# Hybrid encoder layer on eight cores: summing the squares of the keys' columns on VectorE in place of GpSimd

## The diff under test

Seven adds on GpSimd per half become three on VectorE: 2,048 columns, 1,024, and 512 per half. They begin only when all eight squares of the half are there. ScalarE's first square of half 1 now waits for all three sums of half 0. On VectorE `x_norm(0)` and the sums of half 1 stand ahead of the low parts of q's first weights.

```diff
-            sum_squares(0, 1, KT)          # GpSimd: 7 adds of 128x512 per half
-            sum_squares(1, 1, KT)
             pool.wait_ge(mask_loaded, 16)
-            pool.wait_ge(x_summed, 2 * (KT - 1))
+            pool.wait_ge(w_hi, HIGH_EARLY[0])
...
             def sum_squares(half):         # TensorE
                 acc = fill(("x squares", half))
-                pe.wait_ge(x_summed, (KT - 1) * (half + 1))
+                pe.wait_ge(x_summed, 3 * (half + 1))
...
             def x_square(half, k):         # ScalarE
                 if half:
-                    act.wait_ge(x_summed, max(k, 1))
+                    act.wait_ge(x_summed, 3)
...
-            act.wait_ge(x_summed, 2 * (KT - 1))
+            act.wait_ge(x_summed, 6)
             k_high(0, 0)
...
+            def x_sums(half):              # VectorE
+                dve.wait_ge(x_squared, KT * (half + 1))
+                V.tensor_tensor(XTSQ[0][:], XTSQ[0][:], XTSQ[1][:], ALU.add).then_inc(x_summed, 1)
+                dve.wait_ge(x_summed, 3 * half + 1)
+                V.tensor_tensor(XTSQ[0][:, 0:2, :], XTSQ[0][:, 0:2, :], XTSQ[0][:, 2:4, :], ALU.add).then_inc(x_summed, 1)
+                dve.wait_ge(x_summed, 3 * half + 2)
+                V.tensor_tensor(XRSTD[:, half * HALF:(half + 1) * HALF], XTSQ[0][:, 0, :], XTSQ[0][:, 1, :],
+                                ALU.add).then_inc(x_summed, 1)
...
             split_for("v", 0, 0, ahead=0)
+            x_sums(0)
             for i in range(3):             # bias rows out of PSUM
...
             x_low(1, 0, KT)
+            x_norm(0)
+            x_sums(1)
             split_for("q", 0, 1, ahead=0)
-            x_norm(0)
```

More of the change, by code:

```diff
@@ L814, in windows @@
                                             ALU.add).then_inc(window, 1)
[L816 to L826, removed]
             high_parts(0, HIGH_EARLY[0])
-            sum_squares(0, 1, KT)
-            sum_squares(1, 1, KT)
             pool.wait_ge(mask_loaded, 16)
-            pool.wait_ge(x_summed, 2 * (KT - 1))
+            pool.wait_ge(w_hi, HIGH_EARLY[0])
             nc.gpsimd.memset(MASK[P // 2:P, S - DH:S], NEG * DH ** 0.5).then_inc(mask_set, 1)
```

## What the kernel has to compute

```python
def rmsnorm(x, g):
    y = x * rsqrt(mean(x * x, axis=-1) + EPS)       # per token, over 1,024 channels
    return y * g

xn = rmsnorm(h, norm_mix_g)                          # h = x, (1024 tokens, 1024 channels)
proj = xn @ w_in                                     # pool channels, q, k, v
y_a = multiscale_pool(u, w_group, scale) @ w_a_proj
y_b = diff_attention(q, k, v, rel_bias, lam, ...) @ w_b_proj
h = h + (g_a * y_a + g_b * y_b) @ w_out              # gates from xn
h = h + cross_attention(rmsnorm(h), rmsnorm(mem)) @ w_co
h = h + square(relu(rmsnorm(h) @ w_ff1)) @ w_ff2
return rmsnorm(h, final_norm_g)
```

## The kernel as it stood

| | us |
|---|---|
| median of 3 runs | 559.44 (558.37 to 559.91) |
| profiled execution: time / span of its slowest core | 558.69 / 556.9 |
| spans of the eight cores | 544.1 to 556.9 |
| TensorE busy | 502.3 (90%) |
| VectorE busy | 373.3 (67%) |
| ScalarE busy | 289.7 (52%) |
| GpSimd busy | 106.6 (19%) |

### Profiler output for the unedited kernel

How to read it: one execution, slowest core, us unless ns; L and a number is a source line. 1 busy time by engine, 2 the same in 40 slices (tenths; PEclk the granted TensorE clock), 3 DMA queues, 4 the chain that set the end, 5 groups by cost and what they waited for, 6 DMA issues and landing times.

```text
span 556.9 us, 7276 instructions; the slowest of 8 cores (544.1 to 556.9 us)
## 1 busy us (share of the span) xinstructions
PE 502.3 (90%) x2810; PEld 433.4 (78%) x2810; DVE 373.3 (67%) x457; ACT 289.7 (52%) x435; POOL 106.6 (19%) x73
## 2 busy tenths in 40 slices
PE   0799997999989799897998888999999898999995
PEld 0678876799868798686986788878988776888884
DVE  0749588681486604876048685998978568996984
ACT  1854342331232113543133578866777468998682
POOL 0499434060161501622014000000000000000000
PEclk9998999799999899899999797999999999999998
DMA  6995308230256402442039968999997398999981
GB/s 168 270 287 147 108 4 262 56 134 1 49 178 179 126 0 71 156 133 96 1 49 298 331 200 258 283 312 281 311 354 270 70 387 262 312 288 315 303 326 41
DMA packets 65348, 106.88 MB, mean 192 GB/s; under 512 B 3321, under 2 KB 25210, under 8 KB 65058
## 3 DMA queue, kind: packets, MB, share of 16 engines
q1 hardware_dynamic: 65170, 106.34, 62.0%
q10 hardware_dynamic: 144, 0.09, 0.1%
HBM read 103.75 MB, written 2.66 MB: 191 GB/s over the span
## 4 chain that ended last, share of the span: by engine, by line
PE 63%; DVE 17%; ACT 8%; issue 5%; DMA 2%; SPq 2%; POOL 1%; DVEq 0%; ACTq 0%
PE bank L862 18%; PE bank L863 17%; PE bank L864 17%; DVE w_lo L1585 7%; DMA x_t<-in_x_keys_t 2%; PE transpose_banks L887 2%; ACT w_hi L1244 2%; SPq L704 1%; DVE bank L1660 1%; DVE keys_hi_lo L1699 1%; POOL x_rstd L825 1%; ACT keys_hi_lo L1295 1%; PE transpose_banks L899 1%; PE score_banks L932 1%; DVE scores L1711 1%
## 5 line engine op out<-in xcount | busy, mean ns | idle before, releaser
L1585 DVE TENSOR_TENSOR w_lo<-w_raw,w_hi 128x1024 fp32r<-128x1024 f32 x170 | 212.3, 1290 | 28.8 <-POOL w_hi L792 13.6
L1244 ACT ACTIVATE w_hi<-w_raw 128x1024 fp32r<-128x1024 f32 x128 | 127.6, 1051 | 20.6 <-DMA w_raw<-in_w_ff 7.8
L862 PE MATMUL bank<-w_hi,x_t_hi 128*128 128x256 f32 (+1 forms) x288 | 87.8, 305 | 8.4 <-DVE w_lo L1585 8.2
L864 PE MATMUL bank<-w_hi,x_t_lo 128*128 128x256 f32 (+1 forms) x288 | 85.6, 297 | 0.0
L863 PE MATMUL bank<-w_lo,x_t_hi 128*128 128x256 f32 (+1 forms) x288 | 85.6, 297 | 0.0
L792 POOL TENSOR_SCALAR w_hi<-w_raw 128x1024 fp32r<-128x1024 f32 x38 | 49.1, 1305 | 148.9 <-PE bank L864 120.4
L862 PE MATMUL bank<-x_t_hi,w_hi 128*128 128x512 f32 x128 | 54.5, 426 | 18.4 <-DVE x_t_lo L1636 16.1
L1711 DVE CUSTOM_DVE_ANT_0 scores<-score_banks,bias_tile 128x1024 f32<-128x1024 f32 x16 | 19.6, 1222 | 75.4 <-PE score_banks L933 73.7
L862 PEld LDWEIGHTS bank<-w_hi,x_t_hi 128*128 128x128 f32 x288 | 55.7, 193 | 11.6 <-DVE w_lo L1585 8.5
L863 PEld LDWEIGHTS bank<-w_lo,x_t_hi 128*128 128x128 f32 x288 | 55.7, 193 | 1.6 <-issue 0.5
L864 PEld LDWEIGHTS bank<-w_hi,x_t_lo 128*128 128x128 f32 x288 | 55.6, 193 | 1.3
(11 more groups left out here) (205 smaller groups left out, 968.0 us busy)
## 6 DMA issues: line engine op xcount, KB each, us to landing
w_raw<-in_w_ff SPq DMA_DIRECT2D x64, 512.0 KB, 11.1
w_raw<-in_w_in SPq DMA_DIRECT2D x32, 512.0 KB, 8.7
w_raw<-in_w_gate SPq DMA_DIRECT2D x16, 512.0 KB, 7.0
w_raw<-in_w_ckv SPq DMA_DIRECT2D x16, 512.0 KB, 13.7
x_t<-in_x_keys_t SPq DMA_DIRECT2D x8, 512.0 KB, 12.9
bias_tile<-row_scratch SPq DMA_DIRECT2D x8, 512.0 KB, 5.3
w_raw<-in_w_b_proj SPq DMA_DIRECT2D x8, 512.0 KB, 7.1
w_raw<-in_w_a_proj SPq DMA_DIRECT2D x8, 512.0 KB, 8.2
```

The lines of the kernel that those rows point to most:

```text
L862: mm(acc, ah, bh, start=start, stop=False)
L864: return mm(acc, al, bh, start=False, stop=stop)
L1244: A(WH[slot][:], WR[RAW[high][0]][:], ACT.Copy).then_inc(w_hi_act, 1)
L1585: V.tensor_tensor(WL[slot][:], WR[RAW[split][0]][:], WH[slot][:].bitcast(F32), ALU.subtract).then_inc(w_lo, 1)
```

## Measured

The kernel now needs 0.82% less time.

The changed kernel takes 554.83 us (median of 4, lowest 554.26) against 559.67 us (median of 4, lowest 558.37) for the kernel before, timed beside it. The ratio of the undisturbed executions is 0.9918, with a 95% interval of 0.9892 to 0.9943: about 4.6 us of 559.4 faster (3.2 to 6.0).

The account below looks back on a forecast made before the run. TensorE was taken as almost never idle, held up only by GpSimd's half 0 adds. Savings of 1.2 + 0.2 + 1.8 = 3.2 us, less 0.4 for later waits, gave 2.8 us: 556.6 us predicted, range 554.0 to 559.4.

Parts of the forecast that it names:

- TensorE's wait for the first sum: Before TensorE's small products at 40.58 us: its wait of 1.2 us for GpSimd's half 0 adds would go.
- the chain of adds that the prediction blamed: GpSimd's adds for half 0, said to be the one thing holding TensorE up, until its small products start at 40.58 us.
- The lower clock behind the wait: TensorE's nine 512-column products after the wait would take 0.23 us each instead of 0.43, saving 1.8 us.
- the prediction's two terms for it (0.2 and 1.8): Behind TensorE's wait: 0.2 us saved on the small products, 1.8 us on nine products at the higher clock level.
- The sum of 3.2 us: TensorE's total gain: 1.2 us of wait, 0.2 on small products, 1.8 on nine products; 2.8 us after taking off 0.4.
- The 0.4 us taken off: Deduction from TensorE's 3.2 us gain for waits met later on the path through q's transposes and the heads.
- VectorE's price of 4.2 us per half: VectorE's sums estimated at 2.4 + 1.2 + 0.6 us per half; half 0's fit its 5.4 us idle stretch.
- VectorE's low parts of q: Half 1's sums push these back to about where they were, as VectorE's waits for ScalarE go; TensorE needs them later.
- The way to a slower kernel: VectorE becomes the path: half 1's diagonal 4 us late, TensorE stalls and loses its clock; about 561 us.

## Afterwards

### Why the prediction had the direction right and the gain too small

The kernel became 4.6 us faster (559.4 to 554.8 us; ratio 0.9918, 0.9892 to 0.9943). The main cause is that GpSimd's seven adds for the first half of the tokens no longer stand beside VectorE's low parts in the first 50 us. (A low part is what VectorE subtracts, of weights or of x, for the products made from high and low parts.) TensorE lost time to that in three places, as means of the eight cores of one execution each: 1.30 us at a low part of the weights, 1.06 us at the first sum of squares, and 1.27 us behind it; with a further 0.19 that is 3.8 us. The third place needed the reordering on VectorE as well. With only the first half's adds moved to VectorE the two undisturbed executions took 555.8 and 556.3 us, and the mean span of the cores fell by 3.3 us; with only the second half's moved it fell by 0.2 us.

- **TensorE's wait for the first sum, 1.2 us: right in size.** It stood on seven of eight cores at 1.21 us and is gone. It came back on all eight when the first half's adds went back to GpSimd. What made it is narrower than the chain of adds that the prediction blamed: on the seven cores the last of the seven adds took 6.7 us in place of 1.3, with VectorE's eight low parts of x running all through it. On the eighth core these low parts began after that add, and TensorE did not wait. The traces show this; no run moved that add or the low parts alone.
- **The lower clock behind the wait, nine products at 0.43 instead of 0.23 us, 1.8 us: right for the core that was read, not for most.** Three of eight cores of the kernel before fell to the lower level there. Four kept the full one but then waited 1.1 us for the diagonal of the first half's factors, which VectorE made only after two low parts of q's weights (4.3 us for the two, beside GpSimd's adds). So the stretch from the small products that sum over the partitions to the products that spread the factors shrank by 1.65 us on the first kind, where the prediction's two terms for it (0.2 and 1.8) make 2.0, and by 1.3 on the second. The second loss goes only because the change also makes the diagonal earlier; the prediction took that reordering for granted. That the term is not far off on those four cores is luck: their loss had another cause.
- **The sum of 3.2 us, less 0.4 for waits met later, 2.8 in all: mis-sized, and this is the step that failed.** Its terms measured 2.9 us on the core that was read and 2.3 us as a mean of the eight, so they were too large. What it left out is larger than that and partly hid it: GpSimd's first add stopped VectorE ahead of TensorE's values. With the add beside it, a low part of 1,024 columns with both inputs in SBUF took 2.30 us on the kernel before; without, 1.23 us. TensorE was waiting for just that one. With one such add put back into the changed kernel, its result unused, the low part took 2.3 us again on all eight cores and TensorE came 1.1 us later to the small products. The Trainium skill, "SBUF — State Buffer", section "Who interferes with whom", has the rule that of two such instructions one blocks for all of the other; by that rule, and the traces agree, the wait should have stood in the sum. The prediction's own rows had 1.21 us for this operation, while its neighbour in the trace showed 2.30.
- **The 0.4 us taken off: not seen.** Nothing was given back. Spans fell by 4.7 us on average, about 0.9 more than these stretches account for. The rest lies behind the products that spread the second half's factors, where the eight cores take 491.9 us on average before and 491.1 after. No run isolates it, and with only the first half's adds moved that part took 492.3 us, so it may be chance.
- **VectorE's price of 4.2 us per half: right for half 0** (2.29, 1.23 and 0.69 us), where it fills idle time. For half 1 it was 4.2 to 7.0 us, the most on the slowest core, beside GpSimd's add for the mask and its next high part. That cost nothing: TensorE wanted the sum 3.6 us after it was there. VectorE's low parts of q were forecast to stay about where they were; on the slowest cores they began at 47.5 us in place of 42.1, and TensorE did not wait for them either.
- **The way to a slower kernel, VectorE late with a diagonal, about 561 us: the mechanism is real, for the first half's diagonal.** With that diagonal put back behind the sums and the two low parts, TensorE waited 2.9 to 3.8 us on six cores and no gain was left (ratio to the kernel before 0.9985, 0.9949 to 1.0021).
- **Moving the work was not the only way to remove the wait, but the better one.** With all adds left on GpSimd and TensorE's first sum done 3.1 us later, the wait vanished too, but the mean span fell by only 1.5 us (ratio 0.9955, 0.9914 to 0.9996): the adds still stopped VectorE elsewhere.

### What to carry to other kernels

Where a light engine's chain of small operations is seen at one wait, look at each operation of it and at what VectorE does beside it. An operation that is twice or five times as long as its like in the same trace names what it stands beside, and may be a second cost; a third may hide behind the first wait on other cores. Read more than the slowest core before sizing a term. When work is moved onto a busier engine, its place decides: the same three operations gave 4.6 us ahead of idle time and with the diagonal in front, and nothing with the diagonal behind.

### What the runs showed of the hardware

VectorE instructions with two SBUF inputs and GpSimd's adds did not slow each other in proportion; one stood and waited while the other ran at its own pace, and which one paid differed between cores of one execution. With TensorE's sum done later and all adds on GpSimd, one core's last add of the first half, begun just before eight low parts of x, took 6.7 us in place of 1.3, and the low parts 5.4 us together. On another core the engines took turns beside the adds of the second half, and the eight low parts took 14.3 us and the adds 1.55 us each. The add had begun 0.17 us ahead of the low parts on the first core and 0.46 us ahead on the second; what decides between the two patterns is not shown. One wait can thus last longer than one instruction of the other engine: the 6.7 us went over eight of them.

A wait of 1.2 us followed by eight products of one column was followed by the lower clock level on 3 of 7 cores of the kernel before, on 7 of 8 with only the second half's sums moved, on 4 of 8 with only VectorE's order changed, and never at the same products reached without a wait in the changed kernel's eight cores.
